# Mixer stage: gate values turned by mask products, S5 squares and last scaling on ScalarE, other order of parts

**Trace summary.** The page is one execution under the profiler, slowest core; times in us unless marked ns, Lnnn a source line. Parts: engine busy times, 40 slices in busy tenths (PEclk is TensorE's granted clock), DMA queues, the critical chain, the costliest instruction groups (busy, mean ns, idle before and its releaser), DMA issues. The chain is left out here.

```text
span 1716.4 us, 22902 instructions
## 1 busy us (share of the span) xinstructions
PE 1479.4 (86%) x8562; PEld 1208.9 (70%) x8562; DVE 1095.3 (64%) x1708; ACT 796.1 (46%) x1241; POOL 170.6 (10%) x125
## 2 busy tenths in 40 slices
PE   4988996959994798999989955999999999999950
PEld 3878885947672587988888814788778777877840
DVE  4315638768666643621464325988988988888847
ACT  4110004347782332511352212777777777777722
POOL 0000001100004000000000000111211211211103
PEclk9999999969996799999999975999999999999985
DMA  5112002133100230510700132999999999999937
GB/s 192 50 62 86 1 0 45 42 141 123 46 5 4 87 110 25 172 49 1 276 31 37 49 118 99 396 395 397 400 397 397 400 398 396 400 398 397 400 119 295
DMA packets 136319, 319.15 MB, mean 186 GB/s; under 512 B 8808, under 2 KB 27048, under 8 KB 135840
## 3 DMA queue, kind: packets, MB, share of 16 engines
q1 hardware_dynamic: 128496, 290.22, 45.2%
q0 software_dynamic: 7744, 27.86, 4.6%
HBM read 281.62 MB, written 35.85 MB: 185 GB/s over the span
## 5 line engine op out<-in xcount | busy, mean ns | idle before, releaser
L2556 DVE TENSOR_TENSOR gate_low<-raw_gate,gate_high 128x2048 fp32r<-128x2048 f32 x64 | 143.8, 2288 | 39.1 <-ACT gate_high L2515 39.1
L2556 DVE TENSOR_TENSOR down_low<-yT,down_high 128x2048 fp32r<-128x2048 f32 x64 | 143.8, 2288 | 32.5 <-ACT down_high L2515 32.5
L2515 ACT ACTIVATE down_high<-yT 128x2048 fp32r<-128x2048 f32 x64 | 119.1, 1909 | 82.8 <-DMA yT<-in_expert_w_down 82.8
L2515 ACT ACTIVATE gate_high<-raw_gate 128x2048 fp32r<-128x2048 f32 x64 | 119.0, 1908 | 73.1 <-DMA raw_gate<-in_expert_w_gu 42.4
L2556 DVE TENSOR_TENSOR up_low<-raw_up,up_high 128x2048 fp32r<-128x2048 f32 x64 | 143.4, 2281 | 1.2 <-ACT up_high L2515 1.1
L2515 ACT ACTIVATE up_high<-raw_up 128x2048 fp32r<-128x2048 f32 x64 | 119.0, 1908 | 22.6 <-DMA raw_up<-in_expert_w_gu 22.6
L96 PE MATMUL gate_bank<-gate_high,block_high 128*128 128x512 f32 x256 | 104.7, 409 | 14.6 <-DVE block_low L2562 14.6
L96 PE MATMUL down_bank<-down_high,hidden_high 128*128 128x512 f32 x256 | 103.2, 403 | 7.8 <-DVE down_low L2556 7.8
L1486 ACT ACTIVATE probs<-scores,attn_ends 128x128 f32<-128x128 f32 (+1 forms) x192 | 84.0, 439 | 41.0 <-DVE attn_ends L1509 41.0
L96 PE MATMUL up_bank<-up_high,block_high 128*128 128x512 f32 x256 | 103.0, 402 | 0.0
L98 PE MATMUL gate_bank<-gate_high,block_low 128*128 128x512 f32 x256 | 101.3, 396 | 0.0
(11 more groups left out here) (438 smaller groups left out, 3561.0 us busy)
## 6 DMA issues: line engine op xcount, KB each, us to landing
raw_gate<-in_expert_w_gu SPq DMA_DIRECT2D x32, 2048.0 KB, 11.8
raw_up<-in_expert_w_gu SPq DMA_DIRECT2D x32, 2048.0 KB, 11.0
yT<-in_expert_w_down SPq DMA_DIRECT2D x32, 2048.0 KB, 11.8
y_dram<-yT SPq DMA_DIRECT2D x32, 512.0 KB, 11.3
y_dram<-y_zero SPq DMA_DIRECT2D x1, 8192.0 KB, 34.1
mix_chunks<-in_w_in SPq DMA_DIRECT2D x3, 2048.0 KB, 7.9
mixers_ring<-v_dram SPq DMA_DIRECT2D x3, 2048.0 KB, 11.1
mix_out_weights<-in_xattn_w_kv SPq DMA_DIRECT2D x6, 1024.0 KB, 5.7
```

The source lines that it names most:

```text
L2515: act.activation(half_of(k.parts[part][0], half).bitcast(F32R), half_of(k.raw[part], half), ACT.Copy)\
L2556: dve.tensor_tensor(half_of(k.parts[part][1], half).bitcast(F32R), half_of(k.raw[part], half), half_of(k.parts[part][0], half), ALU.subtra ...
```

**Timings so far.**

| | us |
|---|---|
| median of 3 runs (lowest to highest) | 1715.59 (1714.18 to 1716.85) |
| profiled execution, own time | 1718.4 |
| profiled execution, span | 1716.4 |
| 259 to 380 us of it: PE busy | 84.29 |
| the same: DVE busy | 93.77 |
| the same: ACT busy | 51.88 |
| the same: granted PE clock, share of full speed | 0.82 |

**Task.**

```python
def step(carry, xs):                       # mLSTM, over the chunks of a head
    c_st, n_st, m_st = carry
    g_c, a_c, k_c, v_c = xs
    m_new = jnp.maximum(g_c + m_st, jnp.max(a_c, axis=-1))
    decay = jnp.exp(g_c + m_st - m_new)
    w = jnp.exp(a_c - m_new[..., None])
...
h = h.reshape(B, S, W) * norm_gain.astype(f32) + skip.astype(f32) * c.astype(f32)
return (jax.nn.sigmoid(o_pre.astype(f32)) * h).astype(u.dtype)
...
z = jax.nn.gelu(y.reshape(B, S, W))        # S5
out = z * jax.nn.sigmoid(z @ w_glu.astype(f32) + b_glu.astype(f32))
...
y_s = rms_norm(y_s, s5_out_norm[l])
```

**Change tried.** The DRAM trips are replaced by two small products with masks made on VectorE and GpSimd. The sigmoid of the output gate moves ahead of the gates' Exp on ScalarE, the four gate Exps ahead of the query and key evacuations, and the multiplication by the skip gain away from the end of VectorE's list. The second convolution is split around the gate chain. In the S5 mixer, ScalarE takes the squares with their sums and the last scaling, eight token columns each.

The marks of the parts, before and after (parts not listed keep their order among these):

| engine, part | before | after |
|---|---|---|
| PE transposes of gate columns | 31 | 19.5 |
| PE query/key products (`gate` wait now ahead of them) | 23 | 23 |
| PE key/value products | 33 | 26 |
| PE state updates; Toeplitz | 39; 37 | 32; 34 |
| PE S5 recurrent output, halves | 41, 45 | 37, 41 |
| PE scores in chunks | 46 | 38 |
| PE z transposes; GLU; outputs | 53; 56; 60 | 47; 50; 52 |
| DVE S5 input turn, second half; scan | 21; 24 | 20; 22 |
| DVE weighted keys; S5 back-turn, halves | 34; 29, 39 | 27; 28, 32 |
| DVE cmB subtraction; interB; states | 38; 42; 47 | 30; 36; 40 |
| DVE S5 gating; variance; inverse root | 62; 62; 67 | 55; 58; 60 |
| DVE h statistics | 70 | 62 |

```diff
@@ mlstm, sync @@
-        yield 14
-        sp.wait_ge(sem["gate"], 6)
-        for i in range(2):
-            sp.dma_start(dram["gm_dram"][i:i + 1, :].rearrange("a n -> n a"), gm[:, i:i + 1]).then_inc(sem["gm_out"], 16)
...
@@ mlstm, scalar @@
+        yield 5
+        act.activation(k.oT[:, :, :], k.oT[:, :, :], ACT.Sigmoid).then_inc(sem["opened"], 1)
         yield 9
         act.wait_ge(sem["gate"], 1)
         act.activation(tmp[:, 0, :], tmp[:, 0, :], ACT.Exp, scale=-1.0).then_inc(sem["act"], 1)
...
-        act.activation(k.oT[:, :, :], k.oT[:, :, :], ACT.Sigmoid).then_inc(sem["act"], 1)
@@ mlstm, vector @@
+        dve.tensor_reduce(of_chunk[:, :], eye.rearrange("p (h c) -> p c h", c=NC), AX_X, ALU.add).then_inc(sem["masks"], 1)
+        dve.tensor_reduce(of_head[:, :], eye.rearrange("p (h c) -> p h c", c=NC), AX_X, ALU.add).then_inc(sem["masks"], 1)
...
-        conv(1)
+        conv(1, range(2))
         yield 11
...
+        dve.tensor_tensor(by_chunk[:, :, :], broadcast(of_chunk[:, :], 1, 2), broadcast(gm[:, 0:2], 2, NC), ALU.mult)\
+            .then_inc(sem["spread"], 1)
+        yield 11.5
+        conv(1, range(2, 4))
+        yield 14
+        dve.wait_ge(sem["rowed"], 1)
+        dve.tensor_copy(row[:, 0:2, 0:NC], bank[0][0:M_H, 0:2 * NC].rearrange("p (a c) -> p a c", a=2)).then_inc(sem["rows"], 1)
...
+        yield 16
+        dve.wait_ge(sem["spread_back"], 1)
+        for i in range(2):
+            dve.tensor_tensor(by_chunk[:, i, :], of_chunk[:, :], bank[1][0:HC, i:i + NC], ALU.mult).then_inc(sem["rows"], 1)
+        dve.wait_ge(sem["rows"], 3)
+        dve.tensor_reduce(gm[:, 2:4], by_chunk[:, :, :], AX_X, ALU.add).then_inc(sem["rows"], 1)
...
+        yield 44
+        for j in range(HP):
+            dve.tensor_scalar(cT[:, j, :], cT[:, j, :], V("m_skip", j), None, ALU.mult).then_inc(sem["y"], 1)
@@ mlstm, tensor @@
+        yield 13
+        pe.wait_ge(sem["spread"], 1)
+        pe.wait_ge(sem["kv_act"], 2)
+        pe.matmul(bank[0][0:M_H, 0:2 * NC], of_head[:, :], by_chunk[:, :, :].rearrange("p a c -> p (a c)"), start=True, stop=True)\
+            .then_inc(sem["rowed"], 1)
+        yield 15
+        pe.wait_ge(sem["gate"], 7)
+        pe.wait_ge(sem["pad"], 7)
+        pe.matmul(bank[1][0:HC, 0:NC + 1], head_rows[:, :], row[:, 2, :], start=True, stop=True).then_inc(sem["spread_back"], 1)
...
         yield 23
+        pe.wait_ge(sem["gate"], 12)
         pe.wait_ge(sem["silu"], HP)
@@ s5, scalar @@
+        yield 56
+        act.wait_ge(sem["gated"], 1)
+        for t in range(S5_L):
+            act.activation(k.uP[:, t // 4, 3 + (t % 4) * 256:3 + (t % 4 + 1) * 256], z[:, t, :], ACT.Square,
+                           accum_out=stat[:, 0, t:t + 1]).then_inc(sem["norm"], 1)
+        yield 59
+        act.wait_ge(sem["norm"], S5_L + 1)
         act.activation(stat[:, 2, :], stat[:, 1, :], ACT.Sqrt).then_inc(sem["norm"], 1)
-        yield 72
+        yield 61
+        act.wait_ge(sem["inverse"], 1)
+        for t in range(S5_L):
+            act.activation(z[:, t, :], z[:, t, :], ACT.Copy, scale=stat[:, 3, t:t + 1]).then_inc(sem["bt"], 1)
+        yield 65
@@ s5, vector @@
-        tt(zf, zf, flat, ALU.mult)
-        zh = zf.rearrange("p (r x) -> p r x", r=2)
-        tt(sq, zh, zh, ALU.mult)
-        dve.tensor_reduce(stat[:, 0, :].rearrange("p (r t) -> p r t", r=2), sq.rearrange("p r (t h) -> p r t h", h=256),
-                          AX_X, ALU.add).then_inc(sem["norm"], 1)
...
+        dve.tensor_tensor(zf, zf, flat, ALU.mult).then_inc(sem["gated"], 1)
+        yield 58
+        dve.wait_ge(sem["norm"], S5_L)
...
-        dve.tensor_tensor(z, z, broadcast(stat[:, 3, :], 2, 256), ALU.mult).then_inc(sem["bt"], 1)
```

More of the change, by code:

```diff
@@ L716, in mlstm @@
     col = st.sbuf("col", [P, 4, HP, NC])
+    of_chunk = st.sbuf("mask_of_chunk", [HC, NC])
+    of_head = st.sbuf("mask_of_head", [HC, M_H])
+    head_rows = st.sbuf("mask_head_rows", [M_H, HC])
+    by_chunk = st.sbuf("ends_by_chunk", [HC, 2, NC])
     hn = upd
@@ L720, in mlstm @@
     dram = {n: k.nc.dram_tensor(n, sh, F32, kind="Internal").ap() for n, sh in (
-        ("gate_dram", [2 * M_H, S]), ("gm_dram", [2, HC]), ("m_dram", [2, HC]), ("cmax_dram", [M_H, S]),
+        ("gate_dram", [2 * M_H, S]), ("cmax_dram", [M_H, S]),
         ("inter_dram", [M_H, S]))}
     sem = {n: st.sem("m_" + n) for n in (
-        "weights_in gates_out gates_in gm_out gm_in m_out m_in cm_out inter_out cm_in inter_in pad bias "
+        "weights_in gates_out gates_in cm_out inter_out cm_in inter_in pad bias "
         "act gate pool conv silu qk qk_act kv kv_act kv_dve cols cols_dve s_done ew qi u_done u_evac states "
-        "o_done o_evac h_done hT_done y den").split()}
+        "o_done o_evac h_done hT_done y den opened masks spread rowed spread_back rows").split()}
     k.inputs_used = sem["kv"], sem["conv"]
@@ L744, in sync @@
         sp.dma_start(gf[:, :], gd[M_H:, :].rearrange("h (c l) -> (h c) l", l=L)).then_inc(sem["gates_in"], 16)
-        yield 14
-        sp.wait_ge(sem["gate"], 6)
-        for i in range(2):
-            sp.dma_start(dram["gm_dram"][i:i + 1, :].rearrange("a n -> n a"), gm[:, i:i + 1]).then_inc(sem["gm_out"], 16)
[L750 to L760, removed]
+        yield 18
         sp.wait_ge(sem["gate"], 8)
@@ L778, in gpsimd @@
         pool.memset(row[:, 2, 0:1], 0.0).then_inc(sem["pad"], 1)
-        yield 39
+        pool.memset(head_rows[:, :], 1.0).then_inc(sem["pad"], 1)
+        heads = head_rows[:, :].rearrange("h (g c) -> h g c", c=NC)
+        for n, way in enumerate((1, -1)):
+            pool.wait_ge(sem["pad"], 5 + n)
+            pool.affine_select(out=heads, in_=heads, compare_op=ALU.is_ge, fill=0.0, base=0,
+                               pattern=[[way, M_H], [0, NC]], channel_multiplier=-way).then_inc(sem["pad"], 1)
+        yield 31
         pool.wait_ge(sem["ew"], 1)
@@ L803, in scalar @@
             act.activation(cT[:, j, :], cT[:, j, :], ACT.Silu, bias=V("conv_b", j)).then_inc(sem["silu"], 1)
+        yield 17
+        act.wait_ge(sem["gate"], 9)
+        act.activation(dup[:, 1, 0, :], rel[:, :], ACT.Exp, bias=gm[:, 4:5]).then_inc(sem["act"], 1)
+        act.activation(inter[:, :], cmax[:, :], ACT.Exp, scale=-1.0, bias=gm[:, 2:3]).then_inc(sem["act"], 1)
+        act.activation(dup[:, 2, 0, :], tmp[:, 0, :], ACT.Exp, scale=-1.0).then_inc(sem["act"], 1)
+        act.activation(dup[:, 3, 0, :], zero[:, :], ACT.Exp, bias=gm[:, 5:6]).then_inc(sem["act"], 1)
         yield 24
@@ L810, in scalar @@
                            scale=(DH ** -0.5, 1.0)[g // 4]).then_inc(sem["qk_act"], 1)
[L812 to L819, removed]
+        yield 33
         act.wait_ge(k.toeplitz, 16 * S5_L)
@@ L824, in scalar @@
                 "p (c e) -> p c e", e=DH + 1), ACT.Copy).then_inc(sem["u_evac"], 1)
-        yield 43
+        yield 36
         act.wait_ge(sem["pool"], 2)
         act.activation(cmB[:, :, :], cmB[:, :, :], ACT.Exp).then_inc(sem["act"], 1)
-        yield 61
+        yield 53
         for g in range(8):
@@ L833, in scalar, with conv @@
                 "p (c e) -> p c e", e=DH + 1), ACT.Copy).then_inc(sem["o_evac"], 1)
-        yield 74
+        yield 66
         act.wait_ge(sem["h_done"], 4)
         act.activation(stat[:, 1, :], stat[:, 1, :], ACT.Sqrt).then_inc(sem["act"], 1)
-        act.activation(k.oT[:, :, :], k.oT[:, :, :], ACT.Sigmoid).then_inc(sem["act"], 1)
     def vector(dve):
         yield 0
+        eye = k.ident[0:HC, 0:HC]
         dve.tensor_scalar(k.gateT[:, :], k.gateT[:, :], V("gate_b", 0)[0:2 * M_H, :], None, ALU.add).then_inc(sem["bias"], 1)
-        def conv(j):
-            dve.tensor_scalar(cT[:, j, :], k.uP[:, j, 0:S], V("conv_w", 4 * j), None, ALU.mult).then_inc(sem["conv"], 1)
-            for tap in range(1, 4):
+        dve.tensor_reduce(of_chunk[:, :], eye.rearrange("p (h c) -> p c h", c=NC), AX_X, ALU.add).then_inc(sem["masks"], 1)
+        dve.tensor_reduce(of_head[:, :], eye.rearrange("p (h c) -> p h c", c=NC), AX_X, ALU.add).then_inc(sem["masks"], 1)
+        def conv(j, taps):
+            if 0 in taps:
+                dve.tensor_scalar(cT[:, j, :], k.uP[:, j, 0:S], V("conv_w", 4 * j), None, ALU.mult).then_inc(sem["conv"], 1)
+            for tap in taps:
+                if tap == 0:
+                    continue
                 dve.wait_ge(sem["conv"], 4 * j + tap)
@@ L848, in conv @@
                                          in1=cT[:, j, :], op0=ALU.mult, op1=ALU.add).then_inc(sem["conv"], 1)
-        conv(0)
+        conv(0, range(4))
         yield 7
@@ L869, in vector @@
         dve.tensor_tensor(gm[:, 1:2], gm[:, 6:7], cum[:, L - 1:L], ALU.add).then_inc(sem["gate"], 1)
-        yield 23
-        dve.wait_ge(sem["gm_in"], 32)
+        dve.wait_ge(sem["gate"], 6)
+        dve.wait_ge(sem["masks"], 2)
+        dve.tensor_tensor(by_chunk[:, :, :], broadcast(of_chunk[:, :], 1, 2), broadcast(gm[:, 0:2], 2, NC), ALU.mult)\
[5 more added lines that the diff above has]
```

(112 more changed lines are left out.)

**Outcome.** The edit hardly moved the run time (+0.41%).

| | before | after |
|---|---|---|
| median, us (9 runs each) | 1714.57 | 1721.40 |
| ratio, 95% interval | | 1.0041 (1.0031 to 1.0051) |
| profiled span, us | 1716.4 | 1719.0 |

The account below looks back on a forecast made before the run. VectorE was taken as the mixer stage's busiest engine, mostly waiting for TensorE, with in-order ScalarE; stage-end shifts count in full. About +4.5 us, less nearly 1 for TensorE's clock, gave 1719.3 us, range 1712.5 to 1723.5.

Parts of the forecast that it names:

- the key-value products: TensorE, mixer stage: they follow the query and key products and take 5.75 us, so weighted keys are done near 309 us.
- the tail: End of mixer stage: ScalarE's squares follow output evacuation, now ending about 346.6 us; h statistics move from 347.76 to near 352.3.
- The main cause: TensorE, mixer stage: query and key products, formerly at 283.4 us under the S5 input turn, wait for gate columns until near 296.
- the sigmoid delays the gate chain by about 1 us: ScalarE, stage front: sigmoid of 1.91 us and a 1.28 us table load precede the gates' Exp; gate chain about 1 us later.
- The S5 input turn: VectorE: gate chain, two convolution taps behind it and about 1.5 us of mask operations move this turn some 4 us.
- The weighted keys: VectorE, after the key-value products: done near 309 us, about 1 us later than before.
- The term for the clock: TensorE: nearly 1 us taken off the loss, for a clock that may hold better with the products packed.
- TensorE reached the GLU: Mixer stage: about 3 us late, with the first half back-turn behind the weighted keys and Toeplitz products done later.
- removing the DRAM trip buys little: Mixer stage: the gate values' old DRAM trip was hidden behind S5 work, so its removal gains little; no size given.

**Why the prediction was right.**

The forecast was slower, 1719.3 us with a range to 1723.5; the nine runs gave 1721.4, 0.41% over the kernel before. The loss was forecast as 3.7 us; it was 6.8 in time and 5.9 in the stage. The direction and the main mechanism were right, and the loss was taken too small. That the time still fell in the range is in part luck, since two errors went the other way: the key-value products took 1.8 us less than counted and the tail cost 0.8 less. Point by point:

- **The main cause was named, and a run shows it.** The prediction said that the query and key products, once they wait for the gate columns, lose the place under the S5 input turn in which they had been free. They moved from 22.8 to 36.9 us of the stage, and VectorE stood 6.22 us ahead of the weighted keys. With only these products moved ahead of the columns again, the stage went from 112.4 to 107.0 us (106.4 before) and the ratio from 1.0041 to 0.9993 (0.9984 to 1.0003). This order is the main cause of the loss; the slower clock of the products, below, is a part of its price.
- **That the sigmoid delays the gate chain by about 1 us was right as a difference, and more as a price.** The chain started 1.05 us later than before. Moving the sigmoid back alone shortened the stage by 3.2 us, which is 1.91 of sigmoid and 1.28 of table load: in the new order nothing else took up that delay. "ScalarE: Activation LUTs" in the Trainium skill, under "What ACT_TABLE_LOAD costs", gives 1283 ns for a load and some 1380 ns more for a drain; the load agrees with the 1.28 us here, but the sigmoid's Activate began 0.01 us behind the load and the stage moved by one load and one sigmoid, with no drain in it.
- **The S5 input turn, counted some 4 us late, was 6.1 late.** The copies on VectorE that the S5 input products wait for came 3.8 us later, about as counted. TensorE then had the second mask product ahead of the S5 input products; it waits for the scan over chunks and held them another 1.5 us. And they took 6.25 us instead of 5.38, at a granted clock of 0.58 and not 0.68.
- **The weighted keys, counted about 1 us late, were 3.2 late.** Against the prediction's count the query and key products began 1.5 us later in the stage and took 9.47 us instead of 7.13, the key-value products took 3.95 instead of the 5.75 counted, and VectorE was done 0.7 us behind them, where the count had nothing.
- **The term for the clock had the wrong sign.** The prediction took nearly 1 us off because TensorE's clock "may hold better with the products packed". TensorE stood 3.48 us, did the columns in 0.69, stood 3.73, and began the query and key products at 0.50 of full clock; straight behind the S5 products they had taken 7.13 us at 1.00. "TensorE: Matmul & The Clock Gate" in the Trainium skill, under "What's actually happening", has a rule with which these rows agree: "the default state is throttled, and activity releases the throttle." A part of the term did come true: the key-value products, now straight behind other products, ran at 1.00 and were 1.80 us shorter than before. The three groups together took 1.4 us more than before (0.87 and 2.34 more, 1.80 less), and over the whole stretch from 259 to 380 us the granted clock was 0.82 in both traces.
- **TensorE reached the GLU 5.05 us late, where about 3 had been counted**: the 3.2 us of the weighted keys, and 1.9 for the half back-turn and the Toeplitz products that no longer fill the waits around them, where the count had 2.
- **The tail was mechanism right, size high.** The tail is the end of the stage, where ScalarE takes the squares of the S5 output. VectorE waited 7.58 us for the squares, as foreseen. From the end of the evacuation to the h statistics it took 4.85 us against 3.99 before, 0.9 more where 1.7 had been counted, mostly since a square came every 0.40 us and not 0.49. With squares and scaling on VectorE again the statistics started 0.8 us earlier. Three passes of 2.29 us off the busiest engine were worth less than nothing in the traces, because their replacement stood behind ScalarE's evacuations; in the device times this part is within the noise.
- **Whether removing the DRAM trip buys little was not settled.** From the chunk values to the scan over chunks it took 13.6 us by DRAM before and 4.6 by the mask product after, but with the parts placed as before VectorE waited only 0.34 us for the trip. With the three costly parts undone the columns were copied 32.1 us into the stage instead of 40.6, and the kernel took 0.9968 (0.9958 to 0.9978) of the time before. The stage was then 5.1 us shorter than before; how much of that belongs to the mask products and how much to the other marks was not separated.

**What to carry to other kernels.**

A piece of work that fills another engine's wait costs nothing until it is put behind a new dependency; before moving it, ask what will fill the old gap and what the new wait will hold up. Taking passes off the busiest engine did not pay here, as their new engine reached them late; look at what stands ahead in its queue. When a bundle of edits comes out slower, undo its parts one at a time: here three parts hid a gain of 0.3% behind a loss of 0.7%.

**What the runs showed of the hardware.**

- Stands of TensorE cost in the work behind them. After two of 3.5 and 3.7 us, with 0.69 us of work between them, sixteen 128x512 products took 9.47 us; straight behind other matmuls they took 7.13. After one of 3.08 us, 128 products of 64x65 took 5.52 us; after one of 0.79 they took 3.95. In the kernel before, after one of 9.97 us and one of 0.70, with 0.69 us of work between them, 128 products of 64x64 took 5.75 us; straight behind other products, 3.95.
- ScalarE did a 128x256 Square with its sum at one each 0.40 us, the reading of the accumulator overlapped; the 128x256 Exp with a sum in the attention stage came at one each 0.49 us.
- The bias addition to 8x1024 gate values on VectorE took 4.26 us before and 2.47 after, beside different work of GpSimd in the same time (a 1.80 us memset of 128x2048 came a microsecond later). The cause was not tested.
